# Two ring slots moved forward in the fill order of a diffusion trunk's weight stream, and the exponents of the decays put at another address

## The edit

`expo` (6 KB per partition) moves from 164 KB to 118.5 KB, onto the compressed keys `ckv` (118.5 to 124.5 KB), so ScalarE waits for the context products before it writes the first of them. The slots at 160 and 168 KB, formerly numbers 8 and 9, become numbers 5 and 6 and wait for the sixth row sum (`dve_summed`) alone; the slots at 132.75 and 140.75 KB become 7 and 8, on the conditions that 6 and 7 had; the slot at 116.75 KB becomes number 9, behind the heads.

```diff
-SLOTS = [4, 12, 20, 28, 152, 116.75, 132.75, 140.75, 160, 168, 84, 92, 100, 108, 44, 124.75]
+SLOTS = [4, 12, 20, 28, 152, 160, 168, 132.75, 140.75, 116.75, 84, 92, 100, 108, 44, 124.75]
...
-    expo = at("expo", [NT, 2, TOK], 164)
+    expo = at("expo", [NT, 2, TOK], 118.5)
...
-                elif n == 5:
-                    sp.wait_ge(ctx_done, 2 * KVK)
-                elif n in (6, 7):
-                    sp.wait_ge(q_done, n - 3)
-                    sp.wait_ge(k_done, n - 3)
-                elif n in (8, 9):
+                elif n in (5, 6):
+                    sp.wait_ge(dve_summed, IN_STREAM)
+                elif n in (7, 8):
+                    sp.wait_ge(q_done, n - 4)
+                    sp.wait_ge(k_done, n - 4)
+                elif n == 9:
                     sp.wait_ge(w_turned, ML_HEADS)
-                    sp.wait_ge(dve_summed, IN_STREAM)
...
             fetch_stream(5)
+            fetch_stream(6)
             sp.wait_ge(row_ready, IN_STREAM + 1)
...
-            for n in range(6, 9):
+            for n in range(7, 9):
                 fetch_stream(n)
...
+                    if hd == 0 and d == 0:
+                        act.wait_ge(ctx_done, 2 * KVK)
                     nc.scalar.activation(expo[:, d, :], ps[0:NT, x:x + 2, :].rearrange("p a b -> p (a b)")[:, CTX:],
```

## The program it belongs to

```python
y = jnp.concatenate([from_heads(a), mlstm_output(hm, o, g_hn)], axis=-1) @ w_out
x = layer_norm(ALPHA * x + mod[..., 2, :] * y, ln1_g, ln1_b)
gu = modulate(x, mod, 3) @ w_up                     # (512, 2 * 5632)
f = (silu(dwconv(gu[..., :D_FF])) * gu[..., D_FF:]) @ w_down
x = layer_norm(ALPHA * x + mod[..., 5, :] * f, ln2_g, ln2_b)
# ahead of it, in mlstm_chunkwise: decays between tokens times scores
p = jnp.exp(dmat - m_t[..., None]) * jnp.einsum("bhtd,bhsd->bhts", qc, kc)
```

## Where the time went without the edit

| what | us |
|---|---|
| median of 3 runs (993.19 to 1008.02) | 993.38 |
| the profiled execution's own time | 994.32 |
| its span, slowest core (core 6) | 992.7 |
| spans of the cores | 983.2 to 992.7 |
| TensorE matmul busy | 868.5 (87%) |
| VectorE / ScalarE / GpSimd busy | 349.5 / 191.1 / 118.9 |
| DMA moved | 313.01 MB, mean 315 GB/s |
| down projections (L2047): TensorE idle for ring transfers | 33.6 |
| output, gate and up projections (L2001): the same | 1.7 |

### Profiler output for the unedited kernel

The page is one execution under the profiler, slowest core; times in us unless marked ns, Lnnn a source line. Parts: engine busy times, 40 slices in busy tenths (PEclk is TensorE's granted clock), DMA queues, the critical chain, the costliest instruction groups (busy, mean ns, idle before and its releaser), DMA issues.

```text
span 992.7 us, 12577 instructions; the slowest of 8 cores (983.2 to 992.7 us)
## 1 busy us (share of the span) xinstructions
PE 868.5 (87%) x4540; PEld 461.5 (46%) x4540; DVE 349.5 (35%) x484; ACT 191.1 (19%) x321; POOL 118.9 (12%) x211
## 2 busy tenths in 40 slices
PE   3588899989898998999989997999999999977664
PEld 0254566647566776477867223333333333322211
DVE  0132335996765867487777103000000000000002
ACT  0131322431121312434322001121111111100100
POOL 0000002112221221020010000121122121100000
PEclk9988999999998998998999997999999999999998
DMA  8999998969999999996799999999999999999994
GB/s 257 328 339 332 326 332 253 330 229 319 328 331 323 332 318 330 332 292 231 249 326 312 277 345 341 330 335 343 337 333 339 343 328 340 344 337 331 340 348 173
DMA packets 60247, 313.01 MB, mean 315 GB/s; under 512 B 7224, under 2 KB 7904, under 8 KB 36308
## 3 DMA queue, kind: packets, MB, share of 16 engines
q1 hardware_dynamic: 41674, 244.95, 74.2%
q0 software_dynamic: 18432, 67.12, 20.6%
q10 hardware_dynamic: 80, 0.13, 0.0%
HBM read 311.55 MB, written 0.57 MB: 314 GB/s over the span
## 4 chain that ended last, share of the span: by engine, by line
PE 40%; DMA 33%; SPq 14%; DVE 7%; issue 4%; ACT 2%; DVEq 0%; POOL 0%; POOLq 0%; ACTq 0%
SPq L591 14%; DMA dve_w<-ada 13%; PE ps L2001 11%; DMA wada<-ada 8%; DMA ring<-stream 7%; PE ps L1924 5%; DMA wv<-w_v 3%; PE ps L1941 3%; PE ps L1544 2%; DVE dve_acc L1110 2%; PE ps L1553 2%; DMA raw<-z_w 2%; PE ps L1908 2%; PE ps L1760 1%; PE ps L1542 1%
## 5 line engine op out<-in xcount | busy, mean ns | idle before, releaser
L2001 PE MATMUL ps<-ring,x 128*64 128x512 f32 x704 | 163.4, 604 | 1.7 <-DMA ring<-stream 1.7
L1110 DVE SCALAR_TENSOR_TENSOR dve_acc<-dve_w,cT_s,dve_acc 128x1024 f32<-128x1024 f32 x90 | 115.4, 1283 | 62.4 <-DMA dve_w<-ada 59.4
L2047 PE MATMUL ps<-ring,h_all 128*64 128x512 f32 x352 | 84.5, 601 | 33.6 <-DMA ring<-stream 33.6
L2001 PEld LDWEIGHTS ps<-ring,x 128*64 128x64 f32 x704 | 46.8, 137 | 99.1 <-issue 98.3
L1504 DVE TENSOR_TENSOR res_f<-ps,gain_f 128x1024 f32<-128x1024 f32 x1 | 1.2, 1225 | 260.2 <-PE ps L2099 260.2
L698 POOL DMA_DIRECT2D dve_w<-ada x96 | 50.8, 530 | 324.5 <-DVE dve_acc L1110 151.6
L1553 PE MATMUL ps<-wada,cpad 128*32 128x512 f32 x256 | 41.9, 732 | 39.7 <-DMA wada<-ada 39.7
L2047 PEld LDWEIGHTS ps<-ring,h_all 128*64 128x64 f32 x352 | 24.5, 136 | 90.3 <-issue 90.3
L1079 DVE TENSOR_TENSOR w_lo<-raw,w_hi 128x1024 fp32r<-128x1024 f32 x22 | 26.9, 1222 | 100.1 <-ACT w_hi L773 99.8
L1578 PE MATMUL ps<-hT_hi,w_hi 128*128 128x256 f32 x112 | 34.3, 306 | 15.3 <-DVE w_lo L1079 15.3
L1924 PE MATMUL ps<-ring,x 128*32 128x512 f32 x352 | 47.1, 607 | 0.0
(11 more groups left out here) (289 smaller groups left out, 1316.9 us busy)
## 6 DMA issues: line engine op xcount, KB each, us to landing
ring<-stream SPq DMA_DIRECT2D x147, 1024.0 KB, 29.4
dve_w<-ada POOLq DMA_DIRECT2D x96, 512.0 KB, 13.2
wada<-ada SPq DMA_DIRECT2D x32, 1024.0 KB, 14.8
raw<-z_w SPq DMA_DIRECT2D x54, 512.0 KB, 10.0
late_w<-ada POOLq DMA_DIRECT2D x32, 512.0 KB, 8.8
wv<-w_v SPq DMA_DIRECT2D x16, 512.0 KB, 10.2
xT_s<-xT SPq DMA_DIRECT2D x4, 1536.0 KB, 19.3
xnat_s<-xnat SPq DMA_DIRECT2D x16, 384.0 KB, 11.1
```

Of the source, the lines that this page charges most:

```text
L1110: nc.vector.scalar_tensor_tensor(acc[:], w[:], cT[:, k:k + 1], acc[:], ALU.mult, ALU.add)\
L2001: mm = nc.tensor.matmul(ps[r * OWN:(r + 1) * OWN, bank, :], x1[:, k + e, NT - OWN:], w[:, e * 512:(e + 1) * 512], start=first and e < 2, s ...
L2047: mm = nc.tensor.matmul(ps[r * OWN:(r + 1) * OWN, c, :], h_all[:, x, :], w[:, cols.start + r * step:cols.stop + r * step], start=(x == 0), ...
```

## Expected

From about 600 us full DMA engines were taken to bound the kernel, so bytes left at the output projection's start count. Early transfers hidden, address free, later idle stretch longer: 0 us gained on the path, 993.0 us, range 990.3 to 996.0.

## Measured

Slower: a run takes 0.7% more time than it did.

| | kernel before | changed kernel |
|---|---|---|
| median of 20 executions each, us | 996.18 | 1001.23 |
| ratio to before | | 1.007 (1.0049 to 1.0091) |
| profiled execution, us | 994.32 | 998.9 |
| mean span of the eight cores in it | 988.2 | 992.1 |
| first to last exponent in the heads, mean of 8 cores | 23.8 | 28.3 |

The change made the kernel slower by 0.7%, some 7 us.

What follows compares the result with a forecast made beforehand.

Steps and rivals of the forecast that it cites:

- the cost of the early transfers: Ahead of the heads: 6.2 us of transfer work into 2.2 us of free DMA time, taken as hidden, 0 us.
- The time of issue: Ahead of the heads: two transfers go out near 415 us, transfer 5 no longer waiting 18.2 us for the context products.
- The alternative that it named: In the heads: late_w lands some 4 us later, delaying VectorE's sums and shifting the heads; 997.4 us, no separate chance given.
- moving a megabyte from behind the heads gains nothing: Near 469 us, behind the heads: one transfer less, worth 3.1 us, only lengthens the DMA engines' idle stretch; 0 us gained.
- the exponents' address and ScalarE's wait cost nothing: Before the first exponents: ScalarE's added wait is one its earlier copies have passed already, so 0 us.
- the loop behind the heads keeps its time: Loop over input tiles: same bytes to fetch, TensorE's 4.0 us wait for wv stays; at most 3.1 us come back.

## Looking back

### Why the prediction was wrong

The main cause: two transfers of 1 MB were sent 1.3 us ahead of the nine sums that VectorE makes from `late_w` tiles, and on DMA engines that were almost full these tiles came later. VectorE waited 8.4 us for them instead of 2.5, the four mLSTM heads took 28.3 us instead of 23.8, and most of the 4.5 us were carried to the end (3.9 us in the mean span of the cores). On a second chip the kernel before took 981.92 to 984.27 us and the changed kernel 989.24 and 989.26 us. With both transfers issued just behind those sums, and all else of the change kept, it took 1.0009 times the time before there (0.9997 to 1.002).

**The step that failed** was the one that put the cost of the early transfers at zero: "I take that as hidden, since the same bytes leave the stretch behind 433 us". The prediction had the two numbers beside it: 2.2 us of free DMA time, and 6.2 us of work put there. The 4 us that do not fit do not disappear; they are paid by whoever else has transfers in flight, and here that was `late_w`, with VectorE waiting behind it. That bytes leave a later stretch is no help to a consumer that needs its own in the earlier one. VectorE was 4.5 of 5 us busy ahead of the heads, so little of such a wait could be hidden. With one of the two transfers early and one behind the sums, VectorE waited 4.5 us and the heads took 24.8 us: 2.0 us more wait made 1.0 us more heads, and with both early 5.9 us made 4.5. So the first 1 to 1.4 us of added wait stayed hidden, and the rest went into the heads.

**The time of issue was misplaced too.** The prediction let the two transfers go out "near 415 us", which on the core that it read, core 6, is 8 us ahead of the sums (they start at 423.1 us there). It left out that they wait for the sixth row sum: 6.8 us on core 0 of the changed kernel, where they went out at 424.7 us. On the other cores it was at 414.9 to 421.7 us, and on all eight 1.3 us ahead of the sums. In the kernel before, transfer 5 was itself among the sums, 10 us behind their start, so that the change brought it forward by 11.4 us against them.

**The alternative that it named was the outcome.** It put the heads' shift, by late sums delayed "some 4 us", at 997.4 us, and gave it too little weight; its range ended at 996.0 us. The mechanism is the one measured. The wait grew by 5.9 us and the heads by 4.5, near the 4 us named, but the whole time by some 7 us. That the slowest core loses some 7 us where the profiled pair shows 3.9 us in the mean of the cores is partly open: the two executions on the second chip show 6.3 us in the mean (984.1 against 977.8). In the heads another execution there shows 5.3 us (28.9 us on four of its cores, against 23.6 us with nothing sent earlier). So the loss differs between executions, and 1 to 2.5 us of it have no name here.

**That moving a megabyte from behind the heads gains nothing was right.** The DMA engines idle there anyway (a share of 0.11 from 475 to 480 us on core 6 before). With the two transfers sent behind the sums, the same number of bytes is out ahead of the loop over the input tiles as in the changed kernel, the idle stretch on core 1 has a DMA share of 0.00 for 5 us, and the time is that of before.

**That the exponents' address and ScalarE's wait cost nothing was right.** With the address changed and nothing sent earlier the heads took 23.6 us, and the kernel 982.42 us in one execution, where the kernel before took 982.85 us at its lowest in the same session.

**That the loop behind the heads keeps its time was right.** TensorE waited 4.9 us for `wv` there on the slowest core, 4.0 before; from last exponent to first gate projection it took 147.3 us in the mean of the cores, 147.7 before.

### What to carry to other kernels

A transfer without urgency that is moved into a stretch where the DMA engines are nearly full had a price here, and the one who paid was the consumer of the other transfers in flight: compare the free share with the bytes put in, then look for the engine that waits for the queue already, however shortly (here 2.5 us), and for the chain behind it. Whether an early prefetch brings anything is decided at the place that it is taken from: here the DMA engines idled there, the gain was nil, and any price was too high. Issued right behind VectorE's nine sums, instead of as soon as their memory was free, the same two transfers cost nothing that could be measured (1.0009, 0.9997 to 1.002).

### What the runs showed of the hardware

Two queues shared the DMA engines, and the urgent tiles had no right of way. On core 1 the queue of the urgent tiles fell from 4.93 to 4.25 MB in 25 us, with the engines' total at 8.04 and 8.24 MB, once the other queue had two ring transfers to send from the start of the sums on. The median time from issue to landing of the 512 KB tiles went from 6.8 to 11.1 us between 412 and 445 us, the longest from 12.4 to 14.0 us; over the eight cores the medians were 5.7 to 9.2 us before and 9.7 to 11.1 us after.

How the two queues took their share shows in shorter windows. On core 1 of the changed kernel the ring transfers were issued at 417.07 us and the next `late_w` tiles from 420.14 us on. From 420 to 425 us (queue, packets, MB, share of the DMA time):

```profile
q1 hardware_dynamic: 271, 1.66, 92.7%
q0 software_dynamic: 25, 0.09, 6.1%
```

and from 425 to 430 us, when both had tiles to move:

```profile
q1 hardware_dynamic: 141, 1.00, 63.3%
q0 software_dynamic: 148, 0.54, 36.7%
```

The packets were nearly equal in number, and the ring's were twice as large in the mean (7.1 and 3.6 KB), so the ring got nearly two thirds of the time and of the bytes. The Trainium skill, "DMA: Bandwidth & Descriptors", section "Queues, rings and completion order", says that each DMA engine goes round-robin between the queues that have work for it, a packet at a time. The counts of 141 and 148 agree with it, as far as the profile counts as a packet what that sentence means; the 25 us above, with 52.2% and 47.4% of the DMA time for the two queues (60.8% and 36.4% before), are too long to tell. The first 4 us are another matter: the tile issued at 420.14 us moved its first packets only at 424 us, while in the kernel before the one issued at 417.21 us did so at 419.5 us. Why it started so late is not shown.
